# GpSimd's, ScalarE's and VectorE's work in the streamed MLP steps reordered, and one weight quarter loaded earlier

**Profile.** How to read it: one execution, slowest core, us unless ns; L and a number is a source line. 1 busy time by engine, 2 the same in 40 slices (tenths; PEclk the granted TensorE clock), 3 DMA queues, 4 the chain that set the end, 5 groups by cost and what they waited for, 6 DMA issues and landing times. The chain is left out here.

```text
span 2830.0 us, 40432 instructions
## 1 busy us (share of the span) xinstructions
PE 2731.5 (97%) x14540; PEld 2328.5 (82%) x14540; DVE 1481.6 (52%) x2242; ACT 1042.7 (37%) x2000; POOL 1581.6 (56%) x1553
## 2 busy tenths in 40 slices
PE   8999999999999999999999999988999999999997
PEld 8878787897888888898888788866897888888896
DVE  2155855573554455537422577854474544555347
ACT  2153151242444333422101288753242443334422
POOL 2111161568888778725211177743268887788834
PEclk9999999999999999999999999999999999999999
DMA  4111235126243543421242445486115434424321
GB/s 137 60 30 45 78 102 208 53 104 224 97 149 126 170 153 114 146 77 34 83 132 90 137 125 149 123 309 225 45 70 199 148 128 170 167 100 148 126 97 67
DMA packets 239616, 349.93 MB, mean 124 GB/s; under 512 B 46560, under 2 KB 126688, under 8 KB 239472
## 3 DMA queue, kind: packets, MB, share of 16 engines
q1 hardware_dynamic: 239472, 348.00, 36.2%
HBM read 289.76 MB, written 58.20 MB: 123 GB/s over the span
## 5 line engine op out<-in xcount | busy, mean ns | idle before, releaser
L1169 POOL TENSOR_TENSOR wsplit<-raw,wsplit 128x512 fp32r<-128x512 f32 x336 | 456.4, 1385 | 187.6 <-ACT wsplit L1632 187.6
L1066 POOL TENSOR_TENSOR wsplit<-raw,wsplit 128x1024 fp32r<-128x1024 f32 x84 | 205.8, 2458 | 621.2 <-ACT wsplit L1441 561.4
L2034 PE MATMUL ps<-wsplit,xt 128*128 128x512 f32 x2160 | 497.4, 391 | 0.0
L2374 PE MATMUL ps<-xm,wsplit 128*128 128x512 f32 x2016 | 470.0, 392 | 10.4 <-POOL wsplit L1169 10.4
L2416 PE MATMUL ps<-wsplit,hu 128*128 128x512 f32 x2016 | 467.8, 390 | 11.9 <-DVE hu L3074 10.3
L2034 PEld LDWEIGHTS ps<-wsplit,xt 128*128 128x128 f32 x2160 | 404.4, 188 | 89.6 <-issue 6.5
L2416 PEld LDWEIGHTS ps<-wsplit,hu 128*128 128x128 f32 x2016 | 376.6, 188 | 94.5 <-issue 14.5
L2374 PEld LDWEIGHTS ps<-xm,wsplit 128*128 128x128 f32 x2016 | 379.0, 189 | 88.8 <-issue 11.2
L1632 ACT ACTIVATE wsplit<-raw 128x1024 fp32r<-128x1024 f32 x168 | 175.9, 1055 | 471.8 <-POOL raw L1175 238.3
L1175 POOL TENSOR_TENSOR raw<-raw 128x512 f32<-128x512 f32 x192 | 262.2, 1389 | 5.0 <-DMA raw<-in_w_down 4.1
L3070 DVE TENSOR_TENSOR Hq<-Hq,ps 128x512 f32<-128x512 f32 x120 | 79.9, 685 | 303.4 <-ACT Hq L1697 182.8
(11 more groups left out here) (254 smaller groups left out, 4456.2 us busy)
## 6 DMA issues: line engine op xcount, KB each, us to landing
xm<-t_scr SPq DMA_DIRECT2D x192, 512.0 KB, 5.5
raw<-in_w_up SPq DMA_DIRECT2D x64, 512.0 KB, 3.8
raw<-in_w_down SPq DMA_DIRECT2D x64, 512.0 KB, 7.0
t_scr<-tu SPq DMA_DIRECT2D x32, 512.0 KB, 2.6
Kc<-in_cache_k SPq DMA_DIRECT2D x7, 2048.0 KB, 11.9
Vc<-in_cache_v SPq DMA_DIRECT2D x7, 2048.0 KB, 10.3
raw<-in_w_in_a SPq DMA_DIRECT2D x24, 512.0 KB, 3.7
out<-kvs SPq DMA_DIRECT2D x36, 256.0 KB, 2.0
```

The source lines that it names most:

```text
L1066: nc.gpsimd.tensor_tensor(wsplit[:, slot, 1, :], raw[:, slot, :], wsplit[:, slot, 0, :].bitcast(F32), ALU.subtract).then_inc(lo_done, 1)
L1169: last = nc.gpsimd.tensor_tensor(wsplit[:, slot, 1, cols], raw[:, src, cols], wsplit[:, slot, 0, cols].bitcast(F32), ALU.subtract)
L2034: last = nc.tensor.matmul(ps[:, u % 6, :], tile_of(xt, a, 2 * j + k, grp * GROUP + t), wsplit[:, (g + j) % 4, c, k * 512:(k + 1) * 512], s ...
L2374: last = nc.tensor.matmul(ps[:, bank + m, :], wsplit[:, U_SLOT[j], a, kt * 256 + m * P:kt * 256 + (m + 1) * P], x, start=(begins and kt == ...
```

**Starting point.**

| | before |
|---|---|
| median of three runs | 2831.85 us |
| profiled execution: time, span | 2831.75 us, 2830.0 us |
| busy, TensorE matmul / weight load | 2731.5 us (97%) / 2328.5 us (82%) |
| busy, GpSimd / VectorE / ScalarE | 1581.6 (56%) / 1481.6 (52%) / 1042.7 us (37%) |
| granted TensorE clock, mean | 0.992 of full speed |

**Computes.**

```python
D_MODEL = 1024; D_FF = 4096; DEPTH = 2

def sqrelu_mlp(x, w_up, w_down):
    return jnp.square(jax.nn.relu(x @ w_up)) @ w_down
...
x = layer_norm(DEEPNORM_ALPHA * x + sqrelu_mlp(x, w_up[layer], w_down[layer]).astype(x.dtype),
               ln_g[layer, 1], ln_b[layer, 1])
```

**Change tried.** The orders of GpSimd, ScalarE and VectorE within a step are changed, and the counters' lists with them. On GpSimd the second hidden sums come before D3's low halves, and the weight differences T3 and T4 and the sample's hidden sum after the third and fourth; D5 comes before D6. On VectorE the sample's low halves come before the last up quarter's eviction, and the signal `t_free` after it instead of at the end of the step. In the first step of a layer the first weight sum S1 comes before the last input sums, U0's low halves right after them, and the sample's difference after those. SyncE issues the first down quarter between slots 1 and 2 of the third term, and the next up quarters 3 and 2 wait for T3 and D6 instead of D3 and D5.

```diff
--- before.py
+++ after.py
@@ -642,12 +642,12 @@
         EMPTIED += [(j, t) for t in DOWN[j][2]]
     EMPTIED += ["s1", "s2"] + [(j, t) for j in (5, 6) for t in DOWN[j][2]]
     SUMS = ["S1", "U0", "U1", "S2", "U2", "S4", "U3", "S3", "U4", "U5", "U6", "D0", "T1", "D1", "T2", (1, 0), (1, 1), "D2",
-            "T3", "T4", "D3", (2, 0), (2, 1), "s", (3, 0), (3, 1), (4, 0), (4, 1), "D4", "D6", "D5"]
+            (2, 0), (2, 1), "D3", (3, 0), (3, 1), (4, 0), (4, 1), "T3", "D4", "s", "D5", "T4", "D6"]
     MADE = ["U0", "U1", "U2", "U3", "U4", ("p", 0), ("p", 1), "U5", "U6", "D0"]
     MADE += [("r12", 0), ("r12", 1), ("q12", 0), ("q12", 1), "D1", ("r22", 0), ("r22", 1), ("q22", 0), ("q22", 1)]
     MADE += [("r11", 0), ("r11", 1), "rx", ("q11", 0), ("q11", 1), "qx", (0, 0), (0, 1), "D2", (1, 0), (1, 1)]
-    MADE += ["sample", "s0", ("r21", 0), ("r21", 1), ("q21", 0), ("q21", 1), "D3", (2, 0), (2, 1), "s1", (3, 0), (3, 1)]
-    MADE += ["D4", (4, 0), (4, 1), "D6", "D5", (5, 0), (5, 1), (6, 0), (6, 1)]
+    MADE += ["sample", "s0", ("r21", 0), ("r21", 1), ("q21", 0), ("q21", 1), "D3", (2, 0), (2, 1), (3, 0), (3, 1)]
+    MADE += [(4, 0), (4, 1), "D4", "s1", "D5", (5, 0), (5, 1), "D6", (6, 0), (6, 1)]
     LOWS = [(0, 0), (0, 1), (1, 0), (1, 1), "s0", (2, 0), (2, 1), (3, 0), (3, 1), (4, 0), (4, 1), "s1", (5, 0), (5, 1),
             (6, 0), (6, 1)]
 
@@ -659,11 +659,16 @@
     def so_far(lay, d, order, what, back=0):
 
         before = POOL_UNITS if order is SUMS else UNITS if order in (MADE, LOWS) else 0
+        if isinstance(d, int) and d == 0 and what in ("S1", "U0"):
+
+            early = 11 if what == "S1" else 3 if order is SUMS else 5
+            return len(order) * NST * lay + before * (lay + 1) + order.index(what) + 1 - early
         return len(order) * d + (len(order) * NST * lay + before * (lay + 1) + order.index(what) + 1 - back * len(order))
 
     def units_so_far(lay, order, n):
 
-        return len(order) * NST * lay + (POOL_UNITS if order is SUMS else UNITS) * lay + n
+        weights = (n > 24) + (n > 32) if order is SUMS else int(n > 12) if order is MADE else 0
+        return len(order) * NST * lay + (POOL_UNITS if order is SUMS else UNITS) * lay + n + weights
 
 
     SLOT_LOADS = [16 * (4 * NST + (i == 0)) for i in range(4)]
@@ -804,7 +809,7 @@
         def up_quarter(q, src):
             sp.dma_start(raw[:, q, :].rearrange("p (k n) -> p k n", n=256), src[q]).then_inc(raw_in[q], 16)
 
-        def terms_in(lay, d, n, xm):
+        def terms_in(lay, d, n, xm, between=None):
 
             for a in range(4):
                 if n and a < 3:
@@ -812,6 +817,8 @@
                 elif n:
                     sp.wait_ge(part_full, so_far(lay, d, FULL, ("u", 2 * n - 2, 1)))
                 sp.dma_start(term_slot(xm, a).bitcast(F32), t_scr[n, a]).then_inc(slot_in[a], 16)
+                if between and a == 1:
+                    between()
 
         def factored_loads(lay, d, xm):
 
@@ -827,13 +834,12 @@
                              .rearrange("(k p) n -> p k n", p=P)).then_inc(raw_in[q], 16)
             terms_in(lay, d, 0, xm)
             terms_in(lay, d, 1, xm)
-            terms_in(lay, d, 2, xm)
-            down_quarter(0, "U4")
+            terms_in(lay, d, 2, xm, between=lambda: down_quarter(0, "U4"))
             down_quarter(3, "U3")
             down_quarter(2, "U5")
             down_quarter(1, "U6")
             terms_in(lay, d, 3, xm)
-            for q, what in ((3, "D3"), (1, "D4"), (0, "D6"), (2, "D5")):
+            for q, what in ((3, "T3"), (1, "D4"), (0, "D6"), (2, "D6")):
                 sp.wait_ge(sums_made, so_far(lay, d, SUMS, what))
                 up_quarter(q, up)
 
@@ -1175,11 +1181,10 @@
                 last = nc.gpsimd.tensor_tensor(raw[:, out, cols], raw[:, a, cols], raw[:, b, cols], op)
             last.then_inc(sums_made, 1)
 
-        def first_weights(lay, d):
+        def first_sum(lay, d):
             for q in (1, 3):
                 pool.wait_ge(raw_in[q], 16 * (2 * d + (G_MLP[lay] // 4 + 3)))
             weights(3, 1, 3, ALU.add)
-            unit(lay, d, "U", 0)
 
         def factored(lay, d, first=False):
             loads = 2 * d + (G_MLP[lay] // 4 + 4)
@@ -1193,7 +1198,8 @@
             def made(what):
                 pool.wait_ge(scalar_made, so_far(lay, d, MADE, what))
             if not first:
-                first_weights(lay, d)
+                first_sum(lay, d)
+                unit(lay, d, "U", 0)
             unit(lay, d, "U", 1)
             summed("U1")
             weights(0, 3, 0)
@@ -1217,25 +1223,25 @@
                 made(("q22", kt))
                 hidden(Z[:, kt, :], Hq[:, kt, 512:1024], Hq[:, 2 + kt, 512:1024], ALU.add)
             unit(lay, d, "D", 2)
-            weights(1, 1, 3)
-            pool.wait_ge(raw_in[2], 16 * loads)
-            summed("D2")
-            weights(0, 2, 0)
-            unit(lay, d, "D", 3)
             for kt in range(2):
                 pool.wait_ge(lows_made, so_far(lay, d, LOWS, (1, kt)))
                 hidden(Z[:, kt, :], Z[:, kt, :], Hq[:, kt, 0:512], ALU.subtract)
-            made("sample")
-            hidden(hs12[:], Hs[:, 0:2, :], Hs[:, 2:4, :], ALU.add)
+            unit(lay, d, "D", 3)
             made(("q21", 1))
             for kt in range(2):
                 pool.wait_ge(lows_made, so_far(lay, d, LOWS, (2, kt)))
                 hidden(Z[:, kt, :], Hq[:, 2 + kt, 0:512], Z[:, kt, :], ALU.subtract)
             for kt in range(2):
                 hidden(Hq[:, kt, 512:1024], Hq[:, kt, 512:1024], Hq[:, kt, 0:512], ALU.subtract)
+            weights(1, 1, 3)
             unit(lay, d, "D", 4)
+            made("sample")
+            hidden(hs12[:], Hs[:, 0:2, :], Hs[:, 2:4, :], ALU.add)
+            unit(lay, d, "D", 5)
+            pool.wait_ge(raw_in[2], 16 * loads)
+            summed("D2")
+            weights(0, 2, 0)
             unit(lay, d, "D", 6)
-            unit(lay, d, "D", 5)
             pool.sem_inc(lo_done, 8)
 
         def input_sums(lay, kts):
@@ -1277,9 +1283,11 @@
             input_sums(lay, (1,))
             for j in (6, 7):
                 split_lo(g + j)
-            input_sums(lay, (2, 3))
+            input_sums(lay, (2,))
+            first_sum(lay, 0)
+            input_sums(lay, (3,))
+            unit(lay, 0, "U", 0)
             sample_difference(lay)
-            first_weights(lay, 0)
             factored(lay, 0, first=True)
             with pool.Fori(1, NST) as d:
                 factored(lay, d)
@@ -1738,26 +1746,26 @@
             for kt in range(2):
                 summed((2, kt))
                 hidden(2, kt)
-            summed("s")
-            nc.scalar.activation(Hs12U[:, 0], hs12[:], ACT.Copy).then_inc(scalar_made, 1)
             used_up((0, DOWN[0][2][-1]))
             for kt in range(2):
                 summed((3, kt))
                 hidden(3, kt)
-            summed("T3")
             used_up((1, DOWN[1][2][-1]))
-            weights(lay, d, "D", 4)
             for kt in range(2):
                 summed((4, kt))
                 hidden(4, kt)
-            summed("T4")
-            used_up("s0")
-            weights(lay, d, "D", 6)
+            summed("T3")
+            weights(lay, d, "D", 4)
+            summed("s")
+            nc.scalar.activation(Hs12U[:, 0], hs12[:], ACT.Copy).then_inc(scalar_made, 1)
             act.wait_ge(raw_in[2], loads)
             used_up((2, DOWN[2][2][-1]))
             weights(lay, d, "D", 5)
             for kt in range(2):
                 hidden(5, kt)
+            summed("T4")
+            used_up("s0")
+            weights(lay, d, "D", 6)
             used_up((3, DOWN[3][2][-1]))
             for kt in range(2):
                 hidden(6, kt)
@@ -1768,8 +1776,9 @@
         def mlp(lay):
             g = G_MLP[lay]
             for i in range(4, UNITS):
+                if i == 12:
+                    first_weights(lay, 0, first=True)
                 input_high(lay, i)
-            first_weights(lay, 0, first=True)
             factored(lay, 0, first=True)
             with act.Fori(1, NST) as d:
                 factored(lay, d)
@@ -3102,9 +3111,11 @@
                 for j in range(2):
                     for kt in range(2):
                         hidden_low(j, kt)
+                sample_low(0, HsU, Hs)
                 for m in range(2):
                     quarter(21, m, 6)
-                sample_low(0, HsU, Hs)
+                dve.wait_ge(part_free, so_far(lay, d, EMPTIED, ("u", 6, 1)))
+                dve.sem_inc(t_free, 12)
                 added(0, slice(0, 2))
                 sample_added(0, 0, 4)
                 added(0, slice(2, 4))
@@ -3128,7 +3139,6 @@
                 added(5)
                 added(6)
                 dve.wait_ge(part_free, so_far(lay, d, EMPTIED, EMPTIED[-1]))
-                dve.sem_inc(t_free, 12)
                 dve.sem_inc(g_free, 2 * TILES)
                 dve.sem_inc(up_r, 12)
                 dve.sem_inc(up_done, 12)
```

**Predicted.** The prediction took TensorE to bound the stretch, almost without a gap. Gains and losses of 9 - 3.2 + 0.7 = 6.5 us gave 2825.4 us, between 2819 and 2831; faster by over 0.2% had chance 0.52.

**Effect.** The edit hardly moved the run time (+0.48%).

The changed kernel takes 2846.15 us (median of five runs, 2844.55 to 2846.55) against 2831.87 us; the ratio is 1.0048, with a 95% interval from 1.0037 to 1.0059. It is slower by 14 us, where 6.5 us of gain were forecast.

What follows compares the result with a forecast made beforehand.

Steps and rivals of the forecast that it cites:

- 9 us of gain: In 12 steps: most of 10.3 us of TensorE's waits before down products won back, about 0.75 us per step.
- The step that failed: In the 12 steps: most of the 10.3 us before down products was expected back as gain, 9 us.
- strongest way to a slower kernel: VectorE's earlier sample low halves make Z late; steps win nothing, starts and last chunks lose 6 us: 2838 us; slower 0.08.
- this part neutral: Earlier load of the first down quarter in each step: wins nothing by itself, since no product waits for D0.
- 0.7 us of gain: At the two last chunks: early signal ends 3.1 us of waits, but late-loaded up quarters' low halves replace most.
- 3.2 us of loss: At the two layers' first steps: TensorE's first product starts at 2176.2 us, not 2174.6, 1.6 us lost per layer.

**Why the prediction was wrong.**

**The main cause, outright.** The change moved the weight differences T3 and T4 out of time that GpSimd had free and into time that it had not. In the kernel before, both (6.49 us) were made almost wholly while ScalarE was not yet done with the high half of D3, the weights of the fourth down product, and D3's low halves followed without an idle gap. In the changed kernel GpSimd stands idle there for 2.77 us, and T3 and T4 come where others wait behind them. The low halves of the next weights, D4, begin 66.4 us after a step's first product instead of 64.5, too late for TensorE (13.3 us of waits in the changed kernel, none before), and D6's end so late that the last two up quarters reach the last chunk late (7.1 us of waits). With T3 put into the idle gap, and ScalarE's rounding of D4 and one load moved with it, D4's low halves begin at 60.8 us and the kernel took 2816.0 us; with T4 alone put there it took 2818.7 us. That is 30 and 27 us less than the changed kernel's 2846.15, and both are faster than the 2831.1 of before.

**The steps: 9 us of gain were forecast, and some 3 us were lost.** The prediction moved the second hidden sum ahead of T3 and T4 to end TensorE's waits for it, and this premise was right: the sum did come early enough, and the 10.3 us of waits for VectorE's low halves behind it are gone. The step that failed is the one that took most of these 10.3 us for gain without asking which operand would be needed next. The prediction gave no time at all for D4, the operand that paid for it: TensorE's waits moved to D4's low halves and grew to 13.3 us. The size was off as well: with no wait left a step takes 87.90 us, the kernel before took 89.25, so about 16 us were to be had in 12 steps. The list of waits shows 11.9 us of them; the down products were also busy for 467.8 us before and for 464.3 us with no wait left, 3.5 us less.

**D4 misses by little, so small delays decide.** D4's low halves come 1.9 us later than in the kernel before. Apart from T3, taking away any one of three small delays takes away most of the wait:
- VectorE's low halves of the sample, put ahead of the last up quarter's eviction, took 1.77 us instead of 0.68 us, and the eviction, ReLU, square and D3 all stand behind them. With the old order alone put back D4's low halves began at 64.5 us, the waits for D4 fell from 13.3 us to none, and the kernel took 2827.7 us. The prediction's strongest way to a slower kernel named this delay but let it fall on the second hidden sum; it fell on D3 and through it on D4. In both orders GpSimd was making the second hidden sum meanwhile: the low halves took 1.77 us where they began 0.51 us into one of its operations (2409.58 and 2409.07), and 0.68 us where they began together with its second one (2400.85 and 2400.84). The trace agrees with the Trainium skill, page "SBUF — State Buffer", section "SBUF: two separate sides", that VectorE's operations with two SBUF inputs and GpSimd's share one pair of ports which one of them holds at a time: the low halves, which read two SBUF tiles, changed with their place, while the eviction pair, which reads PSUM, took 1.27 us in both orders.
- T4 between D5 and D6 pushes the next step's weight sums back, and the next weight difference, T1, comes 31.2 us after a step's first product; with T4 moved into the gap it comes at 29.6 us. The wait for D4 then fell to 2.2 us although T4 had stood behind D4: a loop carries lateness over its end.
- The early load of the first down quarter waits for GpSimd's U4 and holds up the two term slots behind it in SyncE's list; the quarter for T1 then lands later, and GpSimd waits 36.6 us for down quarters instead of 4.1. With the load put back alone the waits for D4 fell to 4.9 us and the kernel took 2833.7 us. The prediction called this part neutral.

**The last chunks: 0.7 us of gain were forecast, and 7 us were lost.** The prediction saw the cause, two up quarters loaded only after D6, and sized it wrongly. TensorE's wait grew from 3.1 to 7.1 us, because T4 and ScalarE's rounding stand between D5 and D6 and put D6's low halves late: they end 80.8 us after a step's first product, where the last low halves of the kernel before ended at 73.6 us. A second loss was not in the sum: after a wait of 3.48 us the granted clock stood at 0.53 in the first 3.2 us of layer 2's last chunk, near the lower of the two levels, and the chunks' products took 103.3 us instead of 100.3; after the 1.53 us of before it stood at 1.00. With T4 in the gap the wait is gone, and the products take 100.3 us again.

**The starts: 3.2 us of loss were forecast, 2.4 us came.** TensorE waits 6.4 us in each layer for the residual additions behind the sample's low halves, as the prediction had it, where it waited 5.2 us for the first weights' low halves before. With the start order put back alone the waits shrank by 2.4 us, but the median stayed at 2846.3 us, so this part is no cause of the measured outcome that can be told from the runs' spread.

**The account.** The profiled span grew by 12.8 us (2830.0 to 2842.8): 2.4 at the starts, 4.0 of longer waits and 3.0 of slower products at the last chunks, and the 3.4 that are left in the steps of layer 2; those of layer 1 together took as long as before. Instead of 9 - 3.2 + 0.7 us of gain the sum was about -3 - 2.4 - 7.

**What to carry to other kernels.**

Before an operation is moved back on an in-order engine, look at what that engine does where the operation stands: work that filled a wait for another engine cost nothing here, and behind the wait it delayed all that followed. When a wait on the bounding engine is to be removed, list the deadlines of the next few operands as well, each with its producer's chain, since the slack there may be small (here 1.9 us of lateness cost 13.3 us in 11 waits); and in a loop follow the last operation of a step into the next one. A wait that grows on TensorE can cost more than its length, in the clock at which the work behind it starts: here, from 1.5 to 3.5 us, about 1.5 us more in each last chunk.

**What was not expected of the hardware.**

A VectorE subtraction of two SBUF tiles of 128x512 took 0.68 us or 1.77 us, both times beside GpSimd's work: 1.77 us where it began 0.51 us into a GpSimd operation, 0.68 us where it began together with one. So swapping two short operations moved D3 behind them by 1.7 us. GpSimd's pairs of 128x512 operations took from 2.5 to 3.44 us, depending on what VectorE did beside them.
